# A hybrid decoder block: the last memory output in a buffer of its own, small operations in another order, and later memory triples

## The chip, the cores and the metric

The kernel runs on the 8 cores of one Trainium2 chip as one program. Each core has a matrix engine (TensorE, PE in the rows), a vector engine (VectorE, DVE), a scalar engine (ScalarE, ACT), GpSimd (POOL) and SyncE (SP), which here issues most of the transfers. Each engine runs its own instructions in order and waits on semaphores. The metric is the device time of the slowest core, in microseconds (us).

## The reference

One layer over 2048 tokens of width 1024. Cut to what matters:

```python
h = rms_norm(x, norm1_g);  z = h @ w_in              # q, k, v of attention; q, f, i, g of the recurrence
qa, ka = rms_norm per head of 64;  va                # 8 heads
for window, dilation in ((128, 1), (512, 4), (2048, 16)):
    o_b, lse_b = dilated_branch(qa, ka, va, window, dilation, slopes)
ya = sum_b softmax(lse)_b * o_b
f = lb + (1 - lb) * sigmoid(f_logit);  S_t = diag(f_t) S_{t-1} + (1 - f_t) i_t^T;  oh = S_t^T silu(qh)
y = concat(ya, rms_norm(oh) * silu(gh)) @ w_out;  x = x + y
mn = rms_norm(mem, mem_norm_g)                       # 256 memory rows
qm = rms_norm(rms_norm(x, norm2_g) @ w_mq);  km, vm = split(mn @ w_mkv);  km = rms_norm(km)
x = x + softmax(qm km^T / 16) vm @ w_mo              # 4 heads of 256
x = x + relu(rms_norm(x, norm3_g) @ w_ff1)^2 @ w_ff2
```

All in float32; each product is formed from a high and a low part of both operands (high by high, high by low, low by high), so three matrix products of 128 columns by 512 stand for one.

## The kernel before

Each core owns 256 of the 2048 tokens (two tiles of 128) and walks over the tokens ahead of it for keys, values and the state of the recurrence. Three stages follow each other, each a block with its own instruction list for every engine; all engines meet at a block's end.

**Stage 1, `project_context`** (about 0 to 445 us). Weights of the input projection come as panels of 512 columns, each in two halves of 1 MB, into `raw[:, half]`. SP issues them in `load_panel` (L356), ScalarE makes the high half from `raw` (`high_weights`, L470), VectorE the low half (`low_weights`, L619), and TensorE waits for it (`w_ready`). A slot is one tile times one panel, 24 products (L798), into one of 5 banks. Slots go in groups of four tiles (RING). Panel 0 is loaded apart from the others; panel 1 (attention queries) is used by slots 4 and 5, panel 2 from slot 6. `split_at` says in which iteration of their loops ScalarE and VectorE split each half panel. In iteration i the two engines also read the banks of the slots that are done (`at(i - 1)`, `at(i - 2)`), norm keys and queries per head (L556, L557, L735, L701), and prepare the next tile (`high_part` L463, L610). Ahead of the loop stand the squares of the core's own x rows (L448), which give their norm (`rstd`), and two small diagonal matrices (L687) from the identity matrix. For a forget slot ("f", "i" in `at`) TensorE forms suffix sums (L835, L837) in one bank, and ScalarE takes their exponential (`key_dec`, L513).

**Stage 2, `mix`** (about 448 to 598). Steps 0 to 80 in a list of 73 items, 48 of attention and 25 of turned rows, each item's parts at a fixed distance of steps; the recurrence runs beside them. Into the same steps 64 triples are put that compute `mn @ w_mkv` of the memory: triple j is three products into `mem_acc` (L1754), at the step that `fill_step(j)` gives. From `fill_step` follow also the steps of the quarter loads on SP (L1208), of their high and low halves (`halves_at`, four and three steps ahead), and of reading the 8 results (`sums_at`, one to three steps behind): ScalarE copies each result to one of two halves of `plain_out` (L1618) and stores it to `kv_mem` (L1607). The stage ends with SP waiting for both stores' semaphores (L1274, L1275).

**Stage 3, `finish`** (598 to the end). SP's queue: panels of `w_out`, `w_mq`, then gains, the memory's keys (L2045), and values (L2052). TensorE runs in order: `w_out` for both tiles and halves, then `w_mq`, scores, values, `w_mo`, and the two large products of the MLP. A half panel again goes through `raw`, a high half on ScalarE (L2133) and a low half on VectorE (L2219). VectorE adds a finished bank to x and scales it (`add`, L2242, L2244); TensorE turns the result (L2462); ScalarE and VectorE make the operand's high and low part (L2072, L2226). For the queries ScalarE sums squares, VectorE takes the mean (L2260), ScalarE a root, VectorE refines it, and ScalarE scales the turned queries (`stage_q`, L2112), which the scores (L2543) need.

## Time and profile before

| | |
|---|---|
| median of the runs | 904.43 us (903.05 and 905.82) |
| the profiled execution | 892.03 us, span 890.2 on core 3 |
| spans of the 8 cores | 874.8 to 890.2 us |
| median of the two dies, granted clock | 884.7 (0.987) and 883.4 (0.984) |
| TensorE busy | 831.5 us, 93% |
| VectorE, ScalarE, GpSimd busy | 529.1 us (59%), 445.1 us (50%), 70.9 us (8%) |

The profiled execution is 12.4 us under the median of the runs, so differences are read in the trace and set against the median. The trace is of core 3, the slowest. The page cuts the span into 40 slices of 22 us; TensorE's busy tenths and its granted clock in them are

```profile
PE   4889999899999999999979899979889999999998
PEclk9999999899999999999999999999999999999999
```

A digit below 9 in the first line is a slice in which TensorE stood still for over a tenth.

### The profile page before, as it was taken

How to read it: one execution, taken by the hardware profiler on the slowest of the kernel's cores; microseconds unless marked ns; L12 is line 12 of the kernel's file. 1: busy time of each engine (PE TensorE's matmuls, PEld its weight loads, DVE VectorE, ACT ScalarE, POOL GpSimd, SP SyncE). 2: the span in 40 equal slices, each digit the busy share in tenths (PEclk: the TensorE clock that was granted, in tenths of full speed). 3: DMA queues.
4: the chain of work that ended last, by engine and by line, in shares of the span. 5: the costliest groups of instructions: out<-in, count | busy, mean ns of one | idle time of the engine just before them, and what ended most of it. 6: DMA issues, size and time to landing. Idle time of an engine off the chain costs nothing. (4 is left out here: it accounts for less than half of the span.)

```text
span 890.2 us, 12445 instructions; the slowest of 8 cores (874.8 to 890.2 us)
## 1 busy us (share of the span) xinstructions
PE 831.5 (93%) x4570; PEld 696.1 (78%) x4570; DVE 529.1 (59%) x948; ACT 445.1 (50%) x742; POOL 70.9 (8%) x89
## 2 busy tenths in 40 slices
PE   4889999899999999999979899979889999999998
PEld 3668987788888888888868666767767898989896
DVE  5484655634774376726476689565566674646462
ACT  3573454446654566554346563653464464535350
POOL 0000100001100120200044053010000000000000
PEclk9999999899999999999999999999999999999999
DMA  7766257354443434224277586648442365555551
GB/s 215 246 209 222 95 188 238 119 182 168 123 159 115 176 143 142 95 95 160 100 184 200 156 230 217 158 181 297 154 155 95 106 218 197 190 189 190 189 189 48
DMA packets 44027, 149.85 MB, mean 168 GB/s; under 512 B 10304, under 2 KB 10688, under 8 KB 33856
## 3 DMA queue, kind: packets, MB, share of 16 engines
q1 hardware_dynamic: 37920, 138.05, 47.6%
q10 hardware_dynamic: 6048, 11.01, 3.3%
q8 instruction: 37, 0.61, 0.3%
q14 instruction: 22, 0.18, 0.1%
HBM read 135.90 MB, written 13.14 MB: 167 GB/s over the span
## 5 line engine op out<-in xcount | busy, mean ns | idle before, releaser
L2219 DVE TENSOR_TENSOR fin_w_lo<-raw,fin_w_hi 128x2048 fp32r<-128x2048 f32 x42 | 95.7, 2290 | 61.9 <-ACT fin_w_hi L2133 61.9
L2133 ACT ACTIVATE fin_w_hi<-raw 128x2048 fp32r<-128x2048 f32 x42 | 79.6, 1908 | 46.8 <-PE fin_total L2530 29.0
L798 PE MATMUL ctx_acc<-ctx_w_hi,keep_a_hi 128*128 128x512 f32 x208 | 84.1, 404 | 17.1 <-DVE ctx_w_lo L637 11.4
L619 DVE TENSOR_TENSOR ctx_w_lo<-raw,ctx_w_hi 128x2048 fp32r<-128x2048 f32 x27 | 61.8, 2291 | 58.6 <-ACT ctx_w_hi L470 58.6
L798 PE MATMUL ctx_acc<-ctx_w_hi,keep_a_lo 128*128 128x512 f32 x208 | 83.3, 401 | 0.0
L798 PE MATMUL ctx_acc<-ctx_w_lo,keep_a_hi 128*128 128x512 f32 x208 | 83.3, 401 | 0.0
L798 PE MATMUL ctx_acc<-ctx_w_hi,ctx_a_hi 128*128 128x512 f32 x200 | 78.2, 391 | 0.0
L798 PE MATMUL ctx_acc<-ctx_w_hi,ctx_a_lo 128*128 128x512 f32 x200 | 78.0, 390 | 0.0
L798 PE MATMUL ctx_acc<-ctx_w_lo,ctx_a_hi 128*128 128x512 f32 x200 | 78.0, 390 | 0.0
L2507 PE MATMUL fin_acc<-fin_a_hi,fin_w_lo 128*128 128x256 f32 x240 | 67.9, 283 | 0.0
L2507 PE MATMUL fin_acc<-fin_a_lo,fin_w_hi 128*128 128x256 f32 x240 | 67.9, 283 | 0.0
L2507 PE MATMUL fin_acc<-fin_a_hi,fin_w_hi 128*128 128x256 f32 x240 | 67.9, 283 | 0.0
L798 PEld LDWEIGHTS ctx_acc<-ctx_w_hi,keep_a_hi 128*128 128x128 f32 x208 | 39.8, 192 | 28.1 <-DVE ctx_w_lo L637 11.8
L441 POOL TENSOR_TENSOR ctx_key<-ctx_key,ctx_upper 128x512 f32<-128x512 f32 x14 | 25.1, 1791 | 349.4 <-ACT ctx_key L569 349.4
L470 ACT ACTIVATE ctx_w_hi<-raw 128x2048 fp32r<-128x2048 f32 x27 | 51.4, 1906 | 1.2 <-DMA raw<-in_w_in 1.2
L2530 PE MATMUL fin_total<-fin_w_hi,fin_u_hi 128*128 128x512 f32 x128 | 49.8, 389 | 0.0
L2530 PE MATMUL fin_total<-fin_w_lo,fin_u_hi 128*128 128x512 f32 x128 | 49.8, 389 | 0.0
L2530 PE MATMUL fin_total<-fin_w_hi,fin_u_lo 128*128 128x512 f32 x128 | 49.8, 389 | 0.0
L798 PEld LDWEIGHTS ctx_acc<-ctx_w_hi,keep_a_lo 128*128 128x128 f32 x208 | 39.8, 191 | 9.7
L798 PEld LDWEIGHTS ctx_acc<-ctx_w_lo,keep_a_hi 128*128 128x128 f32 x208 | 39.9, 192 | 9.3
L1654 ACT ACTIVATE mix_p_sb<-mix_p_sb,mix_o 128x192 f32<-128x192 f32 (+2 forms) x48 | 21.7, 453 | 50.5 <-DVE mix_o L1433 50.2
L2507 PEld LDWEIGHTS fin_acc<-fin_a_lo,fin_w_hi 128*128 128x128 f32 x240 | 46.1, 192 | 0.2
(317 smaller groups left out, 1993.2 us busy)
## 6 DMA issues: line engine op xcount, KB each, us to landing
raw<-in_w_in SPq DMA_DIRECT2D x36, 1024.0 KB, 6.0
raw<-in_w_ff SPq DMA_DIRECT2D x32, 1024.0 KB, 5.1
keep_y<-in_x_rows SPq DMA_DIRECT2D x16, 512.0 KB, 7.3
ctx_x_t<-in_x_t SPq DMA_DIRECT2D x15, 512.0 KB, 7.0
mix_m_w_raw<-in_w_mkv SPq DMA_DIRECT2D x14, 512.0 KB, 5.1
raw<-k_rows SPq DMA_DIRECT2D x23, 256.0 KB, 4.2
mix_v<-v_rows SPq DMA_DIRECT2D x20, 256.0 KB, 4.6
k_rows<-ctx_normed_out ACTq DMA_DIRECT2D x16, 256.0 KB, 2.6
```

Source lines behind the costliest of these rows:

```text
L441: pool.tensor_tensor(key[:, s.tile % RING], key[:, s.tile % RING], upper[:, HH:], ALU.mult).then_inc(key_ready, 1)
L470: act.activation(w_hi[c % 2][half], raw[:, half], ACT.Copy).then_inc(w_hi_ready[half], 1)
L619: dve.tensor_tensor(w_lo[c % 2][half], raw[:, half], w_hi[c % 2][half].bitcast(F32), ALU.subtract).then_inc(w_ready[half], 1)
L798: mm = pe.matmul(out, left, right, start=(k == 0 and j == 0), stop=(k == KT - 1 and j == 2))
L1654: act.activation(p_sb[:, x.ring, 0:x.keys], p_sb[:, x.ring, 0:x.keys], ACT.Exp, scale=-1.0, bias=o[:, HD:HD + 1], accum_out=o[:, HD + 1:HD ...
L2133: act.activation(w_hi[:, c % 2, half], raw[:, half], ACT.Copy).then_inc(w_hi_ready[half], 1)
L2219: dve.tensor_tensor(w_lo[:, c % 2, half], raw[:, half], w_hi[:, c % 2, half].bitcast(F32), ALU.subtract).then_inc(w_ready[half], 1)
L2507: mm = pe.matmul(out, left, right, start=(k == 0 and n == 0), stop=(k == KT - 1 and n == 2))
L2530: mm = pe.matmul(total[:, 2 * c + t], left, right, start=(q == 0 and k == 0 and n == 0), stop=(q == QUARTERS - 1 and k == KT - 1 and n == 2))
```

## The change

It has these parts, all in the diff below.

- Start of stage 1. SP issues the first half of panel 1 right behind the last `x_t` load, ahead of the x rows 2 and 3, and later only its second half. ScalarE makes the high half ahead of the squares of rows 2 and 3, VectorE the low half ahead of the first mean. The two diagonal matrices move into iteration 3 of VectorE's loop. The halves of panel 2 are split one iteration earlier.
- Key decay. ScalarE's exponential of the suffix sums moves from the head of an iteration to the place behind the bank's read in the iteration before.
- Triples. Of `fill_step`, triples 32 to 47 go from j + 11 to j + 13, 48 to 55 from j + 13 to j + 14, 56 to 59 to j + 15, and 60 to 63 from steps 73 to 76 all to step 76. Steps 43 and 44 have no triple any more, steps 59 and 60 have one; step 61 has none; step 76 has four, ahead of the last sums. Loads, halves, copies and stores follow.
- Memory output. `plain_out` and `mem_out` are two buffers instead of two halves of one; the second, `keep_late_out`, lives as long as the kernel. The end of stage 2 waits only for the stores from the first; stage 3 waits for those from the second ahead of its loads of keys and values.
- Stage 3. Two low halves and one high half of weight panels 2 and 3 are made behind the operations that lead to the next turn and to the scaled queries, instead of ahead of them.

```diff
         split_at = {}
-        for c in range(1, len(panels)):
+        split_at[0] = [(1, 1)]
+        for c in range(2, len(panels)):
             for half in range(2):
-                split_at.setdefault(first_slot[c - 1] + half, []).append((c, half))
+                split_at.setdefault(first_slot[c - 1] + half - (c == 2), []).append((c, half))
...
             def load_panel(c):
                 weight, column = panels[c]
-                for half in range(2):
+                for half in range(1 if c == 1 else 0, 2):
...
             load_x_t(3)
+            for q in range(2):
+                sp.wait_ge(w0_ready[q], 1)
+            weight, column = panels[1]
+            sp.dma_start(raw[:, 0], io[f"w_{weight}"][column, :, 0]).then_inc(raw_landed[0], 16)
             load_x(2)
             load_x(3)
             load_panel(1)
...
             high_part(3)
+            high_weights(1, 0)
             square(2)
             square(3)
...
-                s = at(i - 2, "i")
-                if s:
-
-                    j = s.of_kind
-                    act.wait_ge(suffix_full, j + 1)
-
-                    act.wait_ge(gain_full, max(j - 1, 0))
-                    functions(LOG_EXP)
-                    act.activation(key_dec[:, j % 2], suffix[:], ACT.Exp).then_inc(decay_ready, 1)
                 for c, half in split_at.get(i, []):
                     high_weights(c, half)
...
+                s = at(i - 1, "i")
+                if s:
+
+                    j = s.of_kind
+                    act.wait_ge(suffix_full, j + 1)
+
+                    act.wait_ge(gain_full, max(j - 1, 0))
+                    functions(LOG_EXP)
+                    act.activation(key_dec[:, j % 2], suffix[:], ACT.Exp).then_inc(decay_ready, 1)
                 for n in squared_at.get(i, []):
                     square(n)
...
             for n in range(1, RING):
                 gain_and_low(n)
+            low_weights(1, 0)
             dve.wait_ge(gains_landed, 32)
             make_mean(0)
             make_rstd(0)
-            dve.wait_ge(ident_landed, 16)
-            dve.wait_ge(rstd_ready, 1)
-            for t in range(OWN_TILES):
-                dve.tensor_scalar(diag[:, t], ident[:], rstd[:, t:t + 1], None, ALU.mult).then_inc(diag_ready, 1)
             for i in range(NS + LAG + 1):
                 make_bounds(i - 4)
                 for c, half in split_at.get(i, []):
                     low_weights(c, half)
+                if i == RING - 1:
+                    dve.wait_ge(ident_landed, 16)
+                    dve.wait_ge(rstd_ready, 1)
+                    for t in range(OWN_TILES):
+                        dve.tensor_scalar(diag[:, t], ident[:], rstd[:, t:t + 1], None, ALU.mult).then_inc(diag_ready, 1)
...
         return 7 + 2 * (j - FIRST_TRIPLES)
-    return j + (11 if j < 48 else 13)
+    if j < 60:
+        return j + (11 if j < 32 else 13 if j < 48 else 14 if j < 56 else 15)
+    return 76
...
-            for s in range(2):
-                sp.wait_ge(mem_stored[s], 16 * 2 * MEM_TILES)
+            sp.wait_ge(mem_stored[0], 16 * 2 * MEM_TILES)
...
                         act.wait_ge(mem_read, e + 1)
-                        act.dma_start(mem_rows(e), mem_out[:, e % 2]).then_inc(mem_stored[e % 2], 16)
+                        act.dma_start(mem_rows(e), mem_out[e % 2][:]).then_inc(mem_stored[e % 2], 16)
...
             for m in range(MEM_TILES):
+                sp.wait_ge(ahead["mem_stored"][1], 16 * MEM_TILES)
                 sp.dma_start(k_in[:, m], io["kv_mem"][m * P:(m + 1) * P, 0:D]).then_inc(const_landed, 16)
...
             for m in range(MEM_TILES):
+                sp.wait_ge(ahead["mem_stored"][1], 16 * 2 * MEM_TILES)
                 sp.dma_start(v_in[:, m], io["kv_mem"][m * P:(m + 1) * P, D:2 * D]).then_inc(mem_landed, 16)
...
             read_q(0, 0)
-            high_weights(3, (0,))
             first_q_scale(0, 0)
             stage_q(0, 0)
+            high_weights(3, (0,))
             high_weights(3, (1,))
...
                 low_part("x1", t, 0)
-            low_weights(2, (0,))
             add(0, 1, 0)
             low_part("x1", 0, 1)
+            low_weights(2, (0,))
             add(0, 1, 1)
             low_weights(2, (1,))
...
-            low_weights(3, (0,))
             start_q_scale(0, 0)
             finish_q_scale(0, 0)
+            low_weights(3, (0,))
             low_weights(3, (1,))
...
-            keep["plain_out"] = mixing.enter_context(nc.sbuf_tensor("keep_plain_out", [P, 2, BANK], F32))
+            keep["plain_out"] = [mixing.enter_context(nc.sbuf_tensor("keep_plain_out", [P, BANK], F32)), late_out]
```

How the instructions stand, at three places. First VectorE at the start of stage 1, where the low halves (`w_lo`) of panel 1 stand among the x rows' statistics (`ctx_mean`, `keep_rstd`) and the diagonal matrices (written to `ctx_log_f`); before:

```order
19 L54 TENSOR_TENSOR keep_rstd<-keep_rstd,ctx_scratch 128x4
20 L632 TENSOR_SCALAR ctx_minus_rstd<-keep_rstd 128x4
21 L687 TENSOR_SCALAR ctx_log_f<-ident_sb,keep_rstd 128x128 x2
22 L619 TENSOR_TENSOR keep_w_lo<-raw,keep_w_hi 128x2048
23 L732 TENSOR_REDUCE ctx_head_mean<-ctx_squares 128x8
24 L735 TENSOR_SCALAR ctx_head_mean<-ctx_head_mean 128x8
25 L619 TENSOR_TENSOR ctx_w_lo<-raw,ctx_w_hi 128x2048
```

and after:

```order
14 L616 TENSOR_TENSOR ctx_a_lo<-ctx_x_t,ctx_a_hi 128x8x128
15 L625 TENSOR_TENSOR keep_w_lo<-raw,keep_w_hi 128x2048
16 L631 TENSOR_SCALAR ctx_mean<-ctx_sumsq 128x4
...
21 L638 TENSOR_SCALAR ctx_minus_rstd<-keep_rstd 128x4
22 L625 TENSOR_TENSOR ctx_w_lo<-raw,ctx_w_hi 128x2048
23 L740 TENSOR_REDUCE ctx_head_mean<-ctx_squares 128x8
24 L743 TENSOR_SCALAR ctx_head_mean<-ctx_head_mean 128x8
```

The first low half moved ahead of the statistics, the second ahead of the first slot's mean, and the diagonal matrices are gone from this place.

Next ScalarE in stage 1 around the first exponential of the suffix sums (`ctx_key_dec<-ctx_suffix`), where `ctx_a_hi` is the next tile's operand and `ctx_w_hi` the high half of a panel; before:

```order
102 L548 ACTIVATE ctx_log_hi<-ctx_log_f 128x512
103 L582 ACTIVATE ctx_forget<-ctx_acc,keep_rstd 128x512
104 L463 ACTIVATE ctx_a_hi<-ctx_x_t 128x8x128
105 L513 ACTIVATE ctx_key_dec<-ctx_suffix 128x512
106 L470 ACTIVATE ctx_w_hi<-raw 128x2048
```

and after:

```order
102 L545 ACTIVATE ctx_log_hi<-ctx_log_f 128x512
103 L579 ACTIVATE ctx_forget<-ctx_acc,keep_rstd 128x512
104 L598 ACTIVATE ctx_key_dec<-ctx_suffix 128x512
105 L468 ACTIVATE ctx_a_hi<-ctx_x_t 128x8x128
106 L475 ACTIVATE ctx_w_hi<-raw 128x2048
```

The exponential moved ahead of the operand of the next tile.

Last VectorE in stage 3, from the low half of panel 2 on (`fin_w_lo`), with the sums (`fin_x`), the scaled rows that TensorE turns (`fin_xg`) and the operand's low part (`fin_a_lo`), and further down the queries' mean (`fin_q_mean`) and scale; before:

```order
734 L2226 TENSOR_TENSOR fin_a_lo<-fin_turn,fin_a_hi 128x4x128 x2
735 L2219 TENSOR_TENSOR fin_w_lo<-raw,fin_w_hi 128x2048
736 L2242 TENSOR_TENSOR fin_x<-fin_acc,fin_x 128x512
737 L2244 TENSOR_TENSOR fin_xg<-fin_x,fin_g_rep 128x512
738 L2226 TENSOR_TENSOR fin_a_lo<-fin_turn,fin_a_hi 128x4x128
...
758 L2219 TENSOR_TENSOR fin_w_lo<-raw,fin_w_hi 128x2048
759 L2260 TENSOR_SCALAR fin_q_mean<-fin_q_sumsq 128x2
...
764 L2268 TENSOR_SCALAR fin_q_scale<-fin_q_scale,fin_rstd 128x2
765 L2219 TENSOR_TENSOR fin_w_lo<-raw,fin_w_hi 128x2048
```

and after:

```order
734 L2237 TENSOR_TENSOR fin_a_lo<-fin_turn,fin_a_hi 128x4x128 x2
735 L2253 TENSOR_TENSOR fin_x<-fin_acc,fin_x 128x512
736 L2255 TENSOR_TENSOR fin_xg<-fin_x,fin_g_rep 128x512
737 L2237 TENSOR_TENSOR fin_a_lo<-fin_turn,fin_a_hi 128x4x128
738 L2230 TENSOR_TENSOR fin_w_lo<-raw,fin_w_hi 128x2048
...
758 L2271 TENSOR_SCALAR fin_q_mean<-fin_q_sumsq 128x2
...
763 L2279 TENSOR_SCALAR fin_q_scale<-fin_q_scale,fin_rstd 128x2
764 L2230 TENSOR_TENSOR fin_w_lo<-raw,fin_w_hi 128x2048 x2
```

The low half of panel 2 moved behind a sum and a low part, and that of panel 3 behind the queries' scale.

## Rows read from the trace of the kernel before

**Rows 1.** Page, part 1: busy us (share of the span) and instructions of TensorE

```profile
PE 831.5 (93%) x4570; PEld 696.1 (78%) x4570; DVE 529.1 (59%) x948; ACT 445.1 (50%) x742; POOL 70.9 (8%) x89
```

**Rows 2.** Windows of core 3: stretch, us, busy of each engine, PEclk, DMA share, GB/s

```profile
41.00:44.00 3.00, 2.56 (x6) 2.08 (x7) 2.96 (x4) 1.62 (x4) 0.00 (x0) 0.53 0.57 141
44.00:61.00 17.00, 13.30 (x55) 10.08 (x54) 13.60 (x32) 11.55 (x21) 0.00 (x0) 0.98 0.66 202
158.50:164.20 5.70, 5.70 (x14) 4.55 (x15) 4.60 (x6) 5.34 (x7) 0.00 (x0) 0.51 0.10 22
562.00:587.30 25.30, 23.76 (x159) 20.30 (x158) 16.28 (x77) 18.98 (x57) 1.28 (x1) 1.00 0.78 242
```

**Rows 3.** Timeline, TensorE: start, duration, line, tiles, idle before and its releaser

```profile
41.44 0.79 PE L798 MATMUL ctx_acc<-keep_w_hi,keep_a_hi 128*128 128x512 f32 x1 [3.77 <-DVE keep_w_lo L619]
...
56.25 0.47 PE L798 MATMUL ctx_acc<-ctx_w_hi,keep_a_hi 128*128 128x512 f32 x1 [1.99 <-DVE ctx_w_lo L619]
...
61.19 0.50 PE L798 MATMUL ctx_acc<-ctx_w_hi,keep_a_hi 128*128 128x512 f32 x1 [1.90 <-DVE ctx_w_lo L619]
```

**Rows 4.** Timeline, issues on SP at the start of stage 1

```profile
20.87 0.33 SPq L337 DMA_DIRECT2D ctx_x_t<-in_x_t  x1
...
25.60 0.85 SPq L356 DMA_DIRECT2D raw<-in_w_in  x2
```

**Rows 5.** Timeline, ScalarE, at the start of stage 1

```profile
30.65 1.06 ACT L448 ACTIVATE keep_y<-keep_y 128x1024 f32<-128x1024 f32 x1 [1.75 <-DMA keep_y<-in_x_rows]
...
34.24 1.92 ACT L470 ACTIVATE keep_w_hi<-raw 128x2048 fp32r<-128x2048 f32 x1 [1.68 <-DMA raw<-in_w_in]
...
38.50 1.91 ACT L470 ACTIVATE ctx_w_hi<-raw 128x2048 fp32r<-128x2048 f32 x1 [1.20 <-DMA raw<-in_w_in]
```

**Rows 6.** Timeline, VectorE, at the start of stage 1

```profile
38.70 0.48 DVE L687 TENSOR_SCALAR ctx_log_f<-ident_sb,keep_rstd 128x128 f32<-128x128 f32 x2 [5.07 <-DMA ident_sb<-in_ident]
...
42.09 2.28 DVE L619 TENSOR_TENSOR ctx_w_lo<-raw,ctx_w_hi 128x2048 fp32r<-128x2048 f32 x1
```

**Rows 7.** Timeline, TensorE, the first product after the halt near 155

```profile
158.50 0.77 PE L835 MATMUL ctx_suffix<-ctx_log_hi,ctx_upto_r 128*128 128x512 f32 x1 [3.24 <-ACT ctx_key_dec L513]
```

**Rows 8.** Timeline, ScalarE, around the same halt

```profile
154.83 0.67 ACT L582 ACTIVATE ctx_forget<-ctx_acc,keep_rstd 128x512 f32<-128x512 f32 x1
...
157.78 0.58 ACT L513 ACTIVATE ctx_key_dec<-ctx_suffix 128x512 f32<-128x512 f32 x1
```

**Rows 9.** Timeline, VectorE, around the same halt

```profile
154.96 0.69 DVE L758 TENSOR_TENSOR ctx_log_lo<-ctx_log_f,ctx_log_hi 128x512 fp32r<-128x512 f32 x1
```

**Rows 10.** Timeline, TensorE, triple 32 at step 43 of stage 2

```profile
533.73 0.50 PE L1754 MATMUL mix_mem_acc<-keep_w_hi,keep_a_hi 128*128 128x512 f32 x1 [0.77 <-ACT keep_plain_out L1618]
```

**Rows 11.** Timeline, issues on SP in stage 2

```profile
571.67 0.35 SPq L1208 DMA_DIRECT2D mix_m_w_raw<-in_w_mkv  x1
573.87 0.33 SPq L1202 DMA_DIRECT2D mix_bias<-in_bias  x1
```

**Rows 12.** Timeline, the last issue on ScalarE's queue in stage 2

```profile
593.92 0.33 ACTq L1607 DMA_DIRECT2D kv_mem<-keep_plain_out  x1
```

**Rows 13.** Waits on SP, 590 to 600: us in total, times, longest

```profile
SPq L1275 <- DMA kv_mem<-keep_plain_out: 16.8, 2, 15.6
```

**Rows 14.** Timeline, TensorE, two halts in stage 3

```profile
628.83 1.09 PE L2462 MATMUL fin_turn<-ident_sb,fin_xg 128*128 128x128 f32 x4 [3.47 <-DVE fin_xg L2244]
...
649.71 1.10 PE L2543 MATMUL fin_total<-fin_k_t,fin_q_t 128*128 128x256 f32 x4 [2.60 <-issue]
```

**Rows 15.** Timeline, VectorE, ahead of these halts

```profile
625.06 2.29 DVE L2219 TENSOR_TENSOR fin_w_lo<-raw,fin_w_hi 128x2048 fp32r<-128x2048 f32 x1 [1.11 <-ACT fin_w_hi L2133]
...
630.58 0.69 DVE L2226 TENSOR_TENSOR fin_a_lo<-fin_turn,fin_a_hi 128x512 fp32r<-128x512 f32 x1 [1.90 <-ACT fin_a_hi L2072]
633.58 0.69 DVE L2242 TENSOR_TENSOR fin_x<-fin_acc,fin_x 128x512 f32<-128x512 f32 x1 [2.31 <-PE fin_acc L2507]
...
648.49 0.16 DVE L2260 TENSOR_SCALAR fin_q_mean<-fin_q_sumsq 128x2 f32<-128x2 f32 x1
```

More of the change, by code:

```diff
@@ L560, in _ @@
                         act.wait_ge(plain_stored[j % 2], 16 * (j // 2))
-                        act.activation(plain_out[:, j % 2], bank, ACT.Copy, scale=scale).then_inc(rows_read, 1)
+                        act.activation(plain_out[j % 2][:], bank, ACT.Copy, scale=scale).then_inc(rows_read, 1)
                         act.wait_ge(rows_read, s.read + 1)
-                        act.dma_start(destination(s), plain_out[:, j % 2]).then_inc(plain_stored[j % 2], 16)
+                        act.dma_start(destination(s), plain_out[j % 2][:]).then_inc(plain_stored[j % 2], 16)
                     elif s.kind == "f rows":
@@ L1007, in mix @@
         key_squared = sem("key_squared")
-        mem_stored = [sem(f"mem_stored{s}") for s in range(2)]
+        mem_stored = ahead["mem_stored"]
         rows_landed = ahead["rows"]
@@ L1382, in memory @@
                         newton(dve, mem_chain, 4 * e, key_rstd[:, e], key_mean[:, e], mem_scratch[:])
-                        two = mem_out[:, e % 2].rearrange("p (h c) -> p h c", h=2)
+                        two = mem_out[e % 2][:].rearrange("p (h c) -> p h c", h=2)
                         dve.tensor_tensor(two, two, key_rstd[:, e].unsqueeze(2).broadcast_to([P, 2, MEM]), ALU.mult
@@ L1606, in memory @@
                         act.wait_ge(mem_read, e + 1)
-                        act.dma_start(mem_rows(e), mem_out[:, e % 2]).then_inc(mem_stored[e % 2], 16)
+                        act.dma_start(mem_rows(e), mem_out[e % 2][:]).then_inc(mem_stored[e % 2], 16)
                 for e in sums_at(s, 1):
@@ L2647, in decoder_layer @@
         ident = sb("ident_sb", [P, P])
+        late_out = sb("keep_late_out", [P, BANK])
         y = sb("keep_y", [P, OWN_TILES, D])
@@ L2654, in decoder_layer @@
                      rows=[nc.alloc_semaphore(f"rows_landed{s}") for s in range(4)],
+                     mem_stored=[nc.alloc_semaphore(f"mem_stored{s}") for s in range(2)],
                      gains=nc.alloc_semaphore("gains_landed"), mask=nc.alloc_semaphore("mask_landed"), bias4=nc.alloc_semaphore("bias4_landed"),
```

4 lines of the change are left out of this document (2 added, 2 removed).

## The prediction

> **What bounds the kernel now.** I read the page first: TensorE is busy 93% of the span [rows 1], so nothing that another engine does faster can help except where TensorE stands still, and work taken off TensorE is not part of this change. Then I listed, by the timeline, every halt of TensorE over 0.1 us next to the edited places, and read the granted clock of the stretch behind each in a table by windows. The reader is to see two things there. A halt costs its own length, and a long one costs again: after the halt of 3.77 us that ends at 41.44 [rows 3] the window 41 to 44 has a mean granted clock of 0.53, and after the one of 3.24 us that ends at 158.50 [rows 7] the window 158.5 to 164.2 has 0.51, while 44 to 61 has 0.98 [rows 2], although TensorE is idle for 17.00 − 13.30 = 3.7 us in it, in short halts. 0.5 is the 1.2 GHz level, 1.0 the 2.4 GHz level. A 128x512 product takes 13.30/55 = 0.24 us of TensorE at full clock [rows 2]. Last I looked at what the two block ends wait for.
>
> The sum is made against the profiled execution (span 890.2, time 892.0); the median of the runs is 904.4, so a saving of x us is set at 904.4 − x.
>
> **Start of the first stage.** Panel 1 of the weights comes in two halves of 1 MB, and SP issued both at 25.60, behind the last x_t load (20.87) and ahead of the last two x rows [rows 4]. ScalarE read the last x rows at 30.65, half 0 at 34.24 and half 1 at 38.50, waiting for the transfer each time [rows 5]. On VectorE two small scalings (0.48 us each) stood ahead of the low half and waited until 38.70 for the identity matrix [rows 6]; the low half came behind them and ended where TensorE, done at 41.44 − 3.77 = 37.67, went on [rows 3]. After: half 0 is issued right behind the x_t load, at about 21.3, and no longer stands behind two x rows of 0.5 MB each. Two raw landings in a row are 38.50 − 34.24 = 4.3 us apart, so half 0 lands between 28 (one such gap behind the x_t load, which itself is used from about 25) and 30.65 (where the last x rows landed, the same 1 MB later in the queue). With 1.92 for the high half and 2.28 for the low half [rows 5, 6] it is ready between 32.2 and 34.9: TensorE goes on at 37.67 in either case, and the scalings are covered by its 11.6 us (48 x 0.24) on two slots. So the halt of 3.77 goes, and with it the half clock behind it, 3.0 x (1 − 0.53) = 1.4 us. The x rows slip behind the raw half, by up to 4.3 us, to about 35; their statistics are then ready about 37, one reader's place later than now, and five banks cover that.
>
> What is late next: half 1 (landing 36 to 38.5, low half ready at 40.6 to 42.7), then panel 2. Its split stood behind the third slot's norm and now stands behind the second's. These norms are a chain between ScalarE and VectorE. Its pace: the low half of panel 1, half 1, ended at 42.09 + 2.28 = 44.4 [rows 6], that of panel 2, half 0, at 56.25, where TensorE's wait for it ended [rows 3]; between them lie three norms and one low half, so a norm takes (11.85 − 2.28)/3 = 3.2. Now: 40.6, the first slot's mean, which falls behind it (0.9), two norms (6.4) and the low half make 50.2; TensorE wants it at 37.67 + 11.6 = 49.3. Half 1 follows 61.19 − 56.25 = 4.9 later, as before, at 55.1 to 55.4; TensorE reached that point at 61.19 [rows 3]. Gain 61.2 − 55.4 = **5.8 us**. Bounds: 3.0, if half 1 still lands at 38.5 and the chain starts 2.1 us later; 8.9, if all of 3.77 + 1.4 + 3.7 goes. From here to 155 TensorE is fed without a halt over 0.1 us, so this is kept.
>
> **The decay of the keys.** TensorE's suffix products waited until 158.50 for the exponential that frees their bank (key_dec, L513) [rows 7]. ScalarE ran it at 157.78, but was free for it at 154.83 + 0.67 = 155.5: in between it waited for the a_hi operand of the next tile, which stood ahead [rows 8]. Moved up, it ends at 155.5 + 0.58 = 156.0. The suffix products also need the low part, 154.96 + 0.69 = 155.65 [rows 9]. TensorE goes on at 156.05, having stood 0.8 us instead of 3.24: **2.45**, and the half clock behind it should go too, 5.7 x (1 − 0.51) = 2.8; I take **2.65**, since a little may be left. Sum 5.1. Bounds 2.4 (the clock falls all the same) and 5.5. The a_hi operand slips by 0.6; its tile is not used for many slots.
>
> The rule of the Trainium skill here is that of its page "TensorE: Matmul & The Clock Gate", section "HAM oscillation": each gap long enough brings back the half rate, and the return to full rate is paid again at every one. By it the clock terms (1.4 and 2.8) go with the gaps; were the drop due to something else, both sums would lose them, and the total below would be 9.3 in place of 13.4. The trace agrees as far as it goes (0.53 and 0.51 against 0.98).
>
> **The memory products in the second stage.** Each of the 64 triples is three 128x512 products, 0.7 us. Two leave steps 43 and 44, where one of them waited 0.77 us for its bank [rows 10], for steps 59 and 60, where TensorE has more attention work beside them. Steps 61 to 72 then run two places later in the list, and the last four stand ahead of the last sums. In 562 to 587.3 TensorE is busy 23.76 of 25.3 us [rows 2]: a triple moved inside this stretch is not hidden, it only changes place, so the total of its work stays. I put 1.5 us of gain in the steps near 43 and 1.4 near 61. But the tail gives it back: the four triples need the low halves of the last quarter, which VectorE makes only between the two last joins, so the last sums move by about 0.7 us only, and now two copies of 0.69 follow them, where one did. The awaited transfer is again issued near 593.9, where the last one was [rows 12], 3.1 us to landing at 597.0, and SP's wait for these two is what ended the stage [rows 13]. The buffer that outlives the stage saves the wait for the second transfer only, and that is now one issue later than the first. Net **0**, between a gain of 2 and a loss of 1.5.
>
> **The third stage.** At its first turn VectorE made a low half of the next weights (625.06 to 627.3) ahead of the sum that TensorE's transposition needs, and TensorE stood 3.47 us until 628.83 [rows 14, 15]. After: the sum starts when TensorE's bank is full, 628.83 − 3.47 = 625.4, two operations of 0.69 follow, the turn starts at 626.9. The low half now stands behind the low part of the operand (630.58 before, so 628.7 to 629.3) and ends at 631.6, where the product that needs it started at about 633.5 (the sum that waits for the bank before it) [rows 15]: **2.0**, part of the halt coming back as a new one of about 1 us. Further on TensorE stood 2.60 until 649.71 [rows 14] for the scaled queries: their mean ran at 648.49 [rows 15] behind a high and a low half, 1.9 and 2.3 us, so it could have run at 644.3. Both halves now stand behind the queries. The scores can then start as TensorE comes free, 647.1 − 2.0 = 645.1; but the high half starts at 643.6 (644.3 − 2.0, and 1.2 from the mean to the scores as before), the low half ends at 643.6 + 1.9 + 2.3 = 647.8, and the products behind the scores, which began about 0.8 behind 649.71, wait for it. That is 2.7 in all; I take **2.5**, since the next weights' load is now freed later. Bounds 1 and 6.1 (3.47 + 2.60). The wait on the late memory transfer ahead of the key and value loads is met long before (597.0).
>
> **Sum.** 5.8 + 5.1 + 0 + 2.5 = 13.4 us, 1.5%: the profiled 892.0 becomes 878.6, the median 904.4 becomes **891.0**.
>
> **Rivals.**
> 1. *The start gives its gain back.* The x rows, now behind the raw half, may land behind half 1 too, at 38.5; statistics are then ready at about 40.5, every slot's norm runs 3 to 4 us later than assumed, and panel 2 is as late as before. For it: the transfers of 20 to 38 follow each other without a pause, as each landing above was waited for [rows 5]. Against: the x rows are issued ahead of half 1. It decides from a landing after about 36.5. Then this part gives about 1.5, the sum 9.1, the time 895.3.
> 2. *The clock stays down after the short halts.* TensorE still stands 0.8 us at 155 and about 1 us at 50 and 53; if these were enough for the 1.2 GHz level, 2.65 and up to 1.4 come back, and the time is 895. Against it: the clock of 0.98 in 44 to 61 [rows 2].
> 3. *The third stage moves its waits only.* If the low half that the products behind the scores wait for costs all that was won, the sum is 10.9, the time 893.5. For it: ScalarE and VectorE take 4.2 us for a pair of halves whatever the order.
> 4. *More goes:* if VectorE and ScalarE keep up with panel 2, and the later triples give 2 us, the sum is 5.8 + 3.1 + 2 more, 18.5 and the time 886.
> 5. *Slower than before.* SP issues in order, and in the second stage a load of a memory quarter (571.67) stands ahead of a bias load (573.87) [rows 11]. A quarter's load waits until the low half two quarters back is made, and that is now up to two steps later. If the bias loads come to stand behind it, each attention step waits up to a step's length, 25.3 us over some 14 steps [rows 2] or 1.8 us; from eight such steps on the kernel is slower than before, with ten it takes 909, and 2% slower needs 18. Against it: the load is moved later by the same number of steps as what frees its buffer. One or two such steps would give 893 to 895.
>
> **Chances.** My forecast 0.52; rivals 1, 2 and 3 together 0.27 (0.12, 0.08, 0.07); rival 4 0.15; rival 5 in full 0.02; a remainder 0.04 for losses I don't see. A measurement of this kernel tells about 2%, 18 us, from no change; faster by that much needs 886.3, which only the upper end of rival 4 reaches: 0.12. Slower than 922.5: 0.02. Within: 0.86. The range takes in the low bounds (3.0 + 2.4 − 1.5 + 1 = 4.9 saved, 899.5) and most of the high ones (8.9 + 5.5 + 2 + 6.1 = 22.5, 882): 883 to 900.
>
> **What would show it.** Right: no halt of TensorE near 37.7; its clock near 1.0 there; short halts at about 50 and 53; slot 6's second half at 55 to 56; at 155 a halt under 1 us and no half clock; the next stage starting 11 us earlier than 598.5; the turn of the third stage without a long halt and a halt of 2 us behind the scores. Wrong: the statistics of the x rows late, or bias loads late at steps 60 to 76, or the stage's end waiting for something that is now behind the burst.

## The result, and the profile after

| | before | changed |
|---|---|---|
| first comparison, median of all executions | 905.7 us (10) | 894.3 us (11) |
| first comparison, ratio | | 0.9743 (0.9703 to 0.9782) |
| run `after_again`, ratio | | 0.9864 (0.9846 to 0.9882) |
| the same run, mean of its undisturbed executions | 892.5 us (17) | 880.7 us (4) |

The change made the kernel faster. The first ratio gives 0.9743 x 904.4 = 881.2 us, under the forecast range of 883 to 900; the second gives 892.1, inside it, where 891.0 was forecast. They differ because in many executions two or more cores show a mean granted clock near 0.95 over the whole span, with which the kernel before takes about 905 us instead of 892 to 895: the nine executions of before that the first ratio counts took 901 to 908 us (their clocks are not on record), the five of the changed kernel had no such core (mean 881.4), and "undisturbed" below means that no core's mean clock is under 0.965.

The changed kernel's own trace of the first comparison has four cores near 0.957, so I read that of `after_again` (the same program; time 882.2, cores 869.6 to 880.4). Its page, the parts that answer to [rows 1]:

```profile
span 880.4 us, 12444 instructions; the slowest of 8 cores (869.6 to 880.4 us)
PE 832.5 (95%) x4570; PEld 696.2 (79%) x4570; DVE 527.8 (60%) x948; ACT 444.8 (51%) x742; POOL 68.2 (8%) x89
```

TensorE is busy for 832.5 us, as before (831.5); what went is standing still. The windows of core 3 (stretch, us, busy of each engine, PEclk, DMA share, GB/s), against [rows 2]:

```profile
37.00:44.00 7.00, 7.00 (x33) 5.71 (x32) 4.08 (x8) 4.69 (x7) 0.00 (x0) 1.00 0.96 310
44.00:56.00 12.00, 10.12 (x43) 7.59 (x41) 10.02 (x21) 8.54 (x15) 0.00 (x0) 1.00 0.65 248
56.00:66.00 10.00, 9.81 (x44) 8.04 (x45) 8.87 (x18) 7.63 (x14) 0.00 (x0) 1.00 0.77 274
148.00:154.00 6.00, 5.39 (x24) 4.11 (x24) 4.29 (x4) 5.17 (x7) 0.00 (x0) 1.00 0.00 0
```

From 37 to 44 TensorE runs without a gap at full clock, where it had stood 3.77 us and then run at 0.53. The start on the same core, TensorE against [rows 3], ScalarE against [rows 5], VectorE against [rows 6]:

```profile
51.49 0.47 PE L806 MATMUL ctx_acc<-ctx_w_hi,keep_a_hi 128*128 128x512 f32 x1 [0.41 <-DVE ctx_w_lo L625]
...
56.19 0.50 PE L806 MATMUL ctx_acc<-ctx_w_hi,keep_a_hi 128*128 128x512 f32 x1 [1.66 <-DVE ctx_w_lo L625]
```

```profile
30.66 1.92 ACT L475 ACTIVATE keep_w_hi<-raw 128x2048 fp32r<-128x2048 f32 x1 [1.79 <-DMA raw<-in_w_in]
...
34.01 1.07 ACT L453 ACTIVATE keep_y<-keep_y 128x1024 f32<-128x1024 f32 x1 [0.40 <-DMA keep_y<-in_x_rows]
...
37.22 1.92 ACT L475 ACTIVATE ctx_w_hi<-raw 128x2048 fp32r<-128x2048 f32 x1 [1.31 <-DMA raw<-in_w_in]
```

```profile
32.61 2.29 DVE L625 TENSOR_TENSOR keep_w_lo<-raw,keep_w_hi 128x2048 fp32r<-128x2048 f32 x1 [2.48 <-ACT keep_w_hi L475]
...
49.05 2.29 DVE L625 TENSOR_TENSOR ctx_w_lo<-raw,ctx_w_hi 128x2048 fp32r<-128x2048 f32 x1 [1.01 <-ACT ctx_w_hi L475]
```

Half 0 landed at 30.66, the upper of the two bounds; the last x rows at 34.0, ahead of half 1 at 37.2, so rival 1 did not happen. Two halts are left, 0.41 ending at 51.49 and 1.66 ending at 56.19; the forecast had their ends at 50.2 and at 55.1 to 55.4. The halt near 155 against [rows 7, 8] (TensorE, then ScalarE), and the two in stage 3 against [rows 14, 15] (VectorE, then TensorE):

```profile
149.08 0.47 PE L843 MATMUL ctx_suffix<-ctx_log_hi,ctx_upto_r 128*128 128x512 f32 x1 [0.61 <-ACT ctx_key_dec L598]
```

```profile
145.63 1.06 ACT L468 ACTIVATE ctx_a_hi<-ctx_x_t 128x1024 fp32r<-128x1024 f32 x1 [4.45 <-DVE ctx_x_t L612]
...
148.35 0.59 ACT L598 ACTIVATE ctx_key_dec<-ctx_suffix 128x512 f32<-128x512 f32 x1
149.77 1.06 ACT L468 ACTIVATE ctx_a_hi<-ctx_x_t 128x1024 fp32r<-128x1024 f32 x1 [0.83 <-DVE ctx_x_t L612]
```

```profile
619.30 0.69 DVE L2237 TENSOR_TENSOR fin_a_lo<-fin_turn,fin_a_hi 128x512 fp32r<-128x512 f32 x1 [1.44 <-ACT fin_a_hi L2083]
619.91 2.28 DVE L2230 TENSOR_TENSOR fin_w_lo<-raw,fin_w_hi 128x2048 fp32r<-128x2048 f32 x1
...
636.46 4.49 DVE L2230 TENSOR_TENSOR fin_w_lo<-raw,fin_w_hi 128x2048 fp32r<-128x2048 f32 x2 [1.20 <-ACT fin_w_hi L2144]
```

```profile
622.34 0.47 PE L2518 MATMUL fin_acc<-fin_w_hi,fin_a_hi 128*128 128x512 f32 x1 [0.95 <-DVE fin_w_lo L2230]
...
638.90 0.47 PE L2518 MATMUL fin_acc<-fin_w_hi,fin_a_hi 128*128 128x512 f32 x1 [1.90 <-DVE fin_w_lo L2230]
```

In stage 3 TensorE's halts of 3.47 and 2.60 became 0.95 and 1.90, each behind the low half that was moved.

Per stage, the mean over cores in the traces (stage 2 starts with its first turn on TensorE, stage 3 with its own; cores under a clock of 0.95 in stage 1 left out where there are such). "Lost" is, for 24 to 80 us, the halts and, second, TensorE's busy time times one minus the granted clock. The letters in the names stand for the parts, as said in the next section:

| trace | stage 1 | stage 2 | stage 3 | lost, 24 to 80 |
|---|---|---|---|---|
| before | 443.2 | 149.0 | 291.5 | 6.5 + 2.6 |
| `after_again` | 434.4 | 152.5 | 288.9 | 2.5 + 0.2 |
| `a_only` | 436.9 | 149.1 | 292.2 | 2.8 + 0.0 |
| `a_first` | 440.0 | 148.7 | 291.8 | 4.6 + 1.9 |
| `b_only` | 441.8 | 148.7 | 292.3 | 7.0 + 2.5 |
| `cd_only` | 446.0 | 150.9 | 292.4 | |
| `e_only` | 445.0 | 148.9 | 287.9 | 6.7 + 3.3 |
| `bcde` | 440.8 | 151.2 | 289.0 | 6.4 + 3.1 |
| `acde` | 436.7 | 149.4 | 287.9 | 3.1 + 0.1 |
| `after_pair` | 435.0 | 151.5 | 288.4 | 2.8 + 0.8 |
| `abde_pair` | 436.4 | 148.5 | 288.7 | 3.0 + 0.8 |

### The profile page after: what moved, and what is told of

Its sections match the earlier page's. It is cut to its first block and busy times, and to the rows that moved or that the text cites. A ratio compares the mean times of both kernels' runs of the same rounds, so it can differ in the third digit from the quotient of the medians.

```text
span 894.6 us, 12444 instructions; the slowest of 8 cores (869.1 to 894.6 us)
## 1 busy us (share of the span) xinstructions
PE 848.2 (95%) x4570; PEld 712.7 (80%) x4570; DVE 528.7 (59%) x948; ACT 445.4 (50%) x742; POOL 68.3 (8%) x89
## 5 line engine op out<-in xcount | busy, mean ns | idle before, releaser
L806 PE MATMUL ctx_acc<-ctx_w_hi,keep_a_hi 128*128 128x512 f32 x208 | 85.9, 413 | 14.3 <-DVE ctx_w_lo L643 10.9
L806 PE MATMUL ctx_acc<-ctx_w_hi,ctx_a_hi 128*128 128x512 f32 x200 | 80.9, 404 | 0.0
L806 PE MATMUL ctx_acc<-ctx_w_hi,ctx_a_lo 128*128 128x512 f32 x200 | 80.8, 404 | 0.0
L806 PE MATMUL ctx_acc<-ctx_w_lo,ctx_a_hi 128*128 128x512 f32 x200 | 80.7, 403 | 0.0
L2518 PEld LDWEIGHTS fin_acc<-fin_a_hi,fin_w_hi 128*128 128x128 f32 x240 | 46.0, 192 | 0.7 <-ACT fin_z L2208 0.6
```

What stands on the lines that cost most here:

```text
L806: mm = pe.matmul(out, left, right, start=(k == 0 and j == 0), stop=(k == KT - 1 and j == 2))
L2518: mm = pe.matmul(out, left, right, start=(k == 0 and n == 0), stop=(k == KT - 1 and n == 2))
```

## The experiments

Below A is the new start of stage 1, B the moved exponential, C the triples' steps, D the second buffer with its waits, E stage 3's order. A time given as "undisturbed" is the mean of such executions, against those of before on the same chip; where nothing else is said, a difference of two such means has a standard error of about 1 us.

**Each part alone.** The edit of `a_only`, `b_only`, `cd_only` and `e_only` is that part of the diff above and nothing else.

> The kernel before with the new start of stage 1 alone: the first half of panel 1 issued and split early, panel 2 split an iteration earlier, the diagonal matrices later. Theory 1 (the prediction's sum; the gain beyond it lies in another part): 5.8 us faster, ratio 0.994, the halt of 3.8 us at 41 gone and slot 6's second half at 55 to 56 in place of 61. Theory 2 (the time is that of the slowest core, and the start is where cores differ): 12 to 20 us faster, ratio 0.978 to 0.987, because on the slowest core the halts of the start, and the halt near 155 that follows from them, are longer than in the profiled execution; the spread of the cores' spans shrinks.

Ratio 0.9861 (0.9793 to 0.993). Undisturbed 886.0 against 894.8, 8.8 us; stage 1 is 6.2 us shorter on the mean core and 7.5 on the slowest (448.3 to 440.8). Between the two theories, nearer to the first, but half as much again as the 5.8.

> The kernel before with the exponential of the suffix sums moved ahead of the next tile's operand, alone. Theory 1: 5.1 us faster, ratio 0.994, the halt of 3.2 us near 155 becomes 0.8 and the clock behind it stays at 1.0. Theory 2: 3 to 6 us faster on the cores that were late at the start, nothing on those that were early (in the profile of before two of the cores show no such halt).

Ratio 0.9943 (0.9887 to 1.0); undisturbed 3.2 us. The halt near 155 did not go on every core. On core 5 of this trace TensorE and, ahead of it, ScalarE and VectorE:

```profile
158.97 0.59 PE L835 MATMUL ctx_suffix<-ctx_log_hi,ctx_upto_r 128*128 128x512 f32 x1 [2.26 <-ACT ctx_key_dec L592]
```

```profile
155.53 1.06 ACT L463 ACTIVATE ctx_a_hi<-ctx_x_t 128x1024 fp32r<-128x1024 f32 x1 [5.73 <-DVE ctx_x_t L606]
...
158.24 0.59 ACT L592 ACTIVATE ctx_key_dec<-ctx_suffix 128x512 f32<-128x512 f32 x1
```

```profile
154.27 1.23 DVE L606 TENSOR_TENSOR ctx_x_t<-ctx_x_t,ctx_gains 128x1024 f32<-128x1024 f32 x1 [4.32 <-DMA ctx_x_t<-in_x_t]
```

The halt begins one link further up than I had looked: an x_t tile lands late, its operand is made late, and the logarithm, the read and the exponential all stand behind that operand on ScalarE. Moving the exponential takes out the last link, 2.3 us of whatever there is. The three cores that still halt between 140 and 170 lose 0.9 to 2.3 us there, the other five nothing; before, seven of the eight did, with 0.5 to 3.4.

> The kernel before with the later memory triples and the memory output's second buffer, alone. Theory 1: 0 us, ratio 1.000, stage 2 as long as before within 1 us. Theory 2: 2 to 3 us slower, ratio 1.003, since undisturbed cores of the changed kernel show stage 2 longer by 0.5 to 4 us than those of before. If instead it is over 5 us faster, the missing gain lies here.

Ratio 1.005 (0.9993 to 1.0108); undisturbed 897.1 against 894.8, 2.3 us slower with a standard error of 1.5. By itself this is not clear of noise; for C the side-by-side runs at the end of this section are.

> The kernel before with the three halves of stage 3 moved, alone. Theory 1: 2.5 us faster, ratio 0.997, halts of 3.5 and 2.6 us replaced by two of about 1 and 2. Theory 2: 3 us faster as well (undisturbed cores of the changed kernel show stage 3 some 3 us shorter), so this run tells only whether the size is right. Over 5 us would mean that the clock behind these halts counts more than I put.

Ratio 0.9981 (0.9932 to 1.003); undisturbed 3.9 us faster, and stage 3 is 3.6 us shorter in the trace (291.5 to 287.9). The two agree; the ratio alone would not show it.

**Each part left out.** `after_again` is the changed kernel, `abe`, `acde` and `bcde` lack C and D, B, and A. All four ran on one chip.

> The changed kernel as it is, beside the kernel before on the same chip and in the same rounds. Theory 3 (formed from the single parts: start 6 to 9 us, decay 1 to 2, stage 2 longer by 2 to 5, stage 3 shorter by 3 to 4): 11 to 14 us faster, ratio 0.985 to 0.988; the first measured ratio of 0.974 then held executions of before that were slower for reasons outside the kernel. Rival: 0.974 again, and then the parts help each other by some 10 us.

0.9864 (0.9846 to 0.9882), 11.8 us. The parts alone add up to 8.8 + 3.2 − 2.3 + 3.9 = 13.6, so they do not help each other. The 0.9743 was not seen again; the closest was 0.9813, on a chip where 12 of 17 executions of before had a core under 0.965.

> The changed kernel without the later triples and without the second buffer of the memory output: start, decay and stage 3 only. Theory 3: stage 2 back at 148.3 to 149 us, so 2 us faster than the whole change on every core and about 0.983 of before. The prediction's sum (that part is worth 0): same as the whole change. If it is slower than the whole change, the triples help only once stage 1 is shorter.

0.9848 (0.9822 to 0.9875), undisturbed 878.7 (two executions), 2 us under the whole change. As theory 3 says, but the intervals overlap. In its trace four cores show a clock of 0.81 through stage 2; on the other four stage 2 takes 148.8 us.

> The changed kernel with the exponential of the suffix sums at its old place. The prediction: 5.1 us slower than the whole change. Theory 3: 1 to 2.5 us slower; the halt near 150 is back with 1.4 to 3.5 us on every core, as with the start alone, but without the half clock behind it on most.

0.9911 (0.9895 to 0.9926), undisturbed 884.2: B is worth 3.5 us in the whole. The halt near 150 is back on six cores, 0.3 to 4.0 us. Stage 2 takes only 149.4 us in this trace, though it has the later triples; the other traces with them have 150.9 to 152.5, but for 149.5 in `after_wout` below.

> The changed kernel with the old start of stage 1. The prediction: 5.8 us slower than the whole change. Theory 2 (the start sets the slowest core): 8 to 12 us slower, stage 1 from 437 to 448 us by core as before in place of 432 to 438, and the halt near 155 of about 2 us on the cores whose x_t tile lands late.

1.0 (0.9964 to 1.0036), but this ratio also counts executions of 897 to 900 us with cores at 0.95; undisturbed 889.2, 3.3 us under before: A is worth 8.5 us. The mean core of the undisturbed executions went from 881.3 to 874.1, 7.2.

**What costs in stage 2, and D alone.**

```diff
             sp.wait_ge(out_ready, OWN_TILES)
+            sp.wait_ge(bias1_landed[1], 48)
             for q in range(4):
```

> The changed kernel with one wait more: SP issues the first panel of the output weights in stage 2 (2 MB in four transfers) only once the last bias tile has landed. On cores of the changed kernel VectorE stood up to 3.4 us near step 70 for that tile, which took 8.7 us to land beside those 2 MB, and TensorE's clock fell behind it. Theory 4 (the later triples cost time because steps 60 to 71 now run ahead of their bias tiles): stage 2 shorter by 1 to 3 us on the cores that stood, ratio 0.983 to 0.985 in place of 0.986. Rival (the tiles are late because they are issued late, whatever is behind them): no change, 0.986; if the weights come too late for stage 3, slower.

0.9894 (0.986 to 0.9927), undisturbed 884.3 (standard error 1.5). Stage 2 is 149.5 in the trace, 2 to 3 us under that of the changed kernel, and VectorE's longest wait ended by a bias tile is 0 to 1.9 us by core, where it was 2.0 to 3.6 in `after_again`. So the 2 MB have a part in the late tiles. The time did not follow. In the profiled execution late weights are not the reason: on cores 0 and 1, whose stage 3 took 294 and 292 us, the granted clock is 0.81 from 836 to 876, while their halts in stage 3 (10.4 and 11.2 us) are no longer than those of `after_again` (10.0 to 12.7). What this wait is worth with the full clock stays open.

> The changed kernel with the old steps of the triples, but with the second buffer of the memory output and its later waits. Theory 4: like the kernel without both (0.985), so the buffer brings nothing (the stage's end waits for the last but one store as long as for the last) and the triples' new steps cost 1 to 2 us. Rival: the buffer gains 1 us (0.9835), since stage 3 starts one store earlier.

0.9858 (0.9835 to 0.9881), stage 2 at 148.3. Against `abe` (0.9848, on another chip) the buffer shows no gain in the time. The traces show a small one that I had overlooked: TensorE's halt at the end of stage 2 is 4.36 us on the mean core here, 4.34 in `abde_pair`, and 4.9 to 5.1 in every version without the buffer, 4.8 us at the least on any of their cores. With the later triples it is gone (5.0 to 5.4).

**The start in two steps.** `after_p2late` puts panel 2's split back into its old iterations; `a_first` is A without that step on the kernel before, `a_p2` only that step:

```diff
-                split_at.setdefault(first_slot[c - 1] + half - (c == 2), []).append((c, half))
+                split_at.setdefault(first_slot[c - 1] + half, []).append((c, half))
```

> The changed kernel with the halves of panel 2 split in their old iterations; the early half of panel 1 stays. The prediction's working: of the start's gain about 4 us come from the halt near 37 and its half clock, the rest (2 us, at most 3.7) from panel 2, so 2 to 4 us slower than the whole change, ratio 0.989 to 0.991. Rival: the start's gain of 12 us lies mostly in panel 2 following earlier, and this run loses 6 us or more (0.993 or over).

0.9945 (0.9924 to 0.9965), undisturbed 888.9 against 881.1 for `abde` on the same chip, 7.8 us slower. A part of that is C (below), some 2 to 4; the rest, 4 to 6, is panel 2. Stage 1 alone is 3.0 us longer on the mean core of the trace (439.9 against 436.9). Neither my figure of 2 nor the rival's 6 and over is met cleanly.

> The kernel before with only the first step of the new start: the first half of panel 1 issued and split early, panel 2 split in its old iterations. The prediction's working: the halt near 37 and its half clock go (3.8 + 1.4), 4 to 5 us faster, 0.995. Theory 5 (each of the two steps removes one halt, and both are needed, since what TensorE gains at the first it gives back while it waits for panel 2): 1 to 3 us faster, 0.997 to 0.999, with halts of 4 us or more and half clock near 50 to 60.

0.9947 (0.9854 to 1.004), undisturbed 1.9 us faster. The traces tell more: of 9.1 us lost between 24 and 80, 6.5 stay. Core 3 shows where; the halt at 37 is gone, and

```profile
53.16 0.47 PE L806 MATMUL ctx_acc<-ctx_w_hi,keep_a_hi 128*128 128x512 f32 x1 [3.21 <-DVE ctx_w_lo L625]
...
58.09 0.50 PE L806 MATMUL ctx_acc<-ctx_w_hi,keep_a_hi 128*128 128x512 f32 x1 [1.89 <-DVE ctx_w_lo L625]
```

```profile
58.00:66.00 8.00, 7.92 (x29) 6.39 (x30) 7.69 (x16) 3.81 (x7) 0.00 (x0) 0.79 0.86 257
```

TensorE came to panel 2 at 49.95 instead of 54.26, waited 3.21 us for it instead of 1.99, and ran at half clock behind the second halt, as before. So a good part of what the first step gains is given back, as theory 5 says.

> The kernel before with only panel 2 split one iteration earlier. Theory 5: the halt near 37 stays, those near 50 and 60 get shorter or go, 2 to 5 us faster, 0.995 to 0.998. Rival: without the early half of panel 1 the splits of panel 2 stand ahead of work that panel 1's slots need, and nothing is gained.

One undisturbed execution, 888.3 against 891.7, and stage 1 at 439.4 on six cores, 3.8 us shorter. Either step alone is worth 2 to 4 us, both 8.5; but in stage 1 of the traces the steps alone give 3.1 and 3.8 us and both together 6.2 (`a_only`), so that the two are worth more together than apart is not shown.

> The new start and the moved exponential, nothing else. By the sums of halts and lost clock in the traces (24 to 80: 9.1 us a core before, 2.6 after; 140 to 170: 2.6 before, 0.3 after) 9 us faster, ratio 0.990; if the slowest core gains more than the mean core, 10 to 11 us, 0.988.

One undisturbed execution, 883.0 against 891.7: 8.7 us, the 9 of the halts and clocks.

> The whole change again, as the reference for the three above on the same chip: 12 us faster, 0.9864 as before. If it is nearer to 0.974, the chip decides the size, and the others must be read against it.

0.9841 (0.9713 to 0.997), undisturbed 881.7 (two), 10 us.

**A change beyond it.** `abde_xt` is `abde` with

```diff
+                for n in late[:1]:
+                    load_x_t(n)
                 if i in first_slot and first_slot.index(i) + 2 < len(panels):
                     load_panel(first_slot.index(i) + 2)
-                for n in late:
+                for n in late[1:]:
                     load_x_t(n)
```

> The kernel of the run abde with one order more: SP issues the first of the two late x_t tiles of each group ahead of the next panel instead of behind it. The halt near 150 is what is left of a chain that begins with VectorE's wait for that tile; where the exponential was moved it stands 0 to 1.1 us. Theory: that halt is gone on all cores, 0 to 1 us faster than abde on the slowest core, no more. Rival: the panel's half, now behind the tile, comes late and costs 2 us.

0.9897 (0.9874 to 0.992), undisturbed 885.3, 4 us slower than `abde`. The halt near 150 is gone on all eight cores, as forecast, and it pays nothing, since little of it was left; where the 4 us went is open (the mean core lost 1.5, the slowest 4; in the traces stage 1 is as long as in `abde`, and stage 2 is 1.2 us longer on the mean core, most of it on cores 6 and 7).

**The triples, side by side.** `after_pair` is the whole change, `abde_pair` the same with `fill_step` as before, on one chip.

> The whole change, beside the next kernel on one chip. Theory 4 (the later triples cost in stage 2): stage 2 at 151 to 152.5 us on the mean core, ratio 0.986 to 0.987.

> The whole change with the triples at their old steps. Theory 4: stage 2 at 148.3 to 149.4 us, and 1 to 3 us faster than the whole change, ratio 0.983 to 0.985. The prediction (worth 0): the same ratio within 0.001; then what the trace shows in stage 2 is not paid by the slowest core.

0.9813 (0.9768 to 0.9859) and 0.9801 (0.9766 to 0.9836); undisturbed 883.7 (six) and 879.5 (four), 4.2 us apart, with standard errors of 0.7 and 0.5. Stage 2 is 151.5 against 148.5. About 2 of these 3.0 us lie in the steps. Core 6 of `after_pair` shows how; VectorE's wait, the issues on SP, and what TensorE waited for:

```profile
DVE mix_a_gate L1441 <- DMA mix_bias<-in_bias: 3.1, 1, 3.1
```

```profile
561.22 0.35 SPq L1218 DMA_DIRECT2D mix_m_w_raw<-in_w_mkv  x1
561.61 1.07 SPq L1212 DMA_DIRECT2D mix_bias<-in_bias  x1
564.57 0.80 SPq L1275 DMA_DIRECT2D mix_k_t<-branch  x2
565.41 1.87 SPq L1275 DMA_DIRECT2D mix_v<-branch  x2
```

```profile
570.25 0.06 DVE L1441 MEMSET mix_a_gate<- 1x1 f32 x1 [3.07 <-DMA mix_bias<-in_bias]
```

```profile
571.79 0.41 PE L1772 MATMUL mix_pt<-ident_sb,mix_p_sb 128*128 128x128 f32 x2 [1.79 <-ACT mix_pt_sb L1657]
```

The steps without a triple run faster than their bias tile arrives: 512 KB of memory weights are issued 0.4 us ahead of it, four tiles of `branch` behind it, and it is used 8.6 us after its issue. Such a tile is not slower than with the old steps, it is needed earlier: from issue to landing the eight of them take 6.7 us in the median on this core and 5.6 in `abde_pair`, where one takes 10.6 us on core 1 and VectorE still waits at most 2.5 us for any. On core 1 of `after_again` the same wait was 3.4 us on VectorE and 2.22 on TensorE, and the clock fell (0.79 in 570 to 574 and 0.78 in 574 to 578, where `abde_pair` has 1.00):

```profile
572.63 0.66 PE L1772 MATMUL mix_pt<-ident_sb,mix_p_sb 128*128 128x128 f32 x2 [2.22 <-ACT mix_pt_sb L1657]
```

```profile
570.00:574.00 4.00, 1.78 (x10) 1.48 (x9) 2.80 (x13) 1.93 (x7) 1.04 (x1) 0.79 0.91 295
574.00:578.00 4.00, 3.89 (x22) 3.49 (x21) 3.79 (x14) 1.73 (x6) 0.00 (x0) 0.78 0.15 59
```

The remaining 1 us of the 3.0 lies at the end of stage 2, where TensorE's halt ahead of stage 3 is 5.3 us on the mean core and 4.3 with the old steps. Core 6 of `after_pair` and of `abde_pair`:

```profile
590.53 1.94 PE L2473 MATMUL fin_turn<-ident_sb,keep_y 128*128 128x128 f32 x8 [6.33 <-PEq L942]
```

```profile
587.61 1.94 PE L2471 MATMUL fin_turn<-ident_sb,keep_y 128*128 128x128 f32 x8 [4.33 <-PEq L940]
```

`abde`, the change with the triples at their old steps, is the fastest version I found: on this chip 18.3 us under before in undisturbed executions (897.8), 12.6 on the chip of the run `abde` (893.7 to 881.1).

## Why the prediction was right or wrong

The sum was close and the time was not.

- **The baseline failed.** "A saving of x us is set at 904.4 − x" took the median of two executions for the level of the kernel that I had traced at 892.0. I named the 12 us between them and did not ask what they were. They are cores at a clock near 0.95, as the 29 executions of before beside the first four runs show: 12 undisturbed ones average 894.8, and 12 of the other 17 lie between 904 and 909. The last section shows such cores at work. The two executions that gave 904.4 have no clocks on record, so for them it is an inference from their times. The forecast for the traced level, 878.6, met 880.7. The first comparison set five undisturbed executions of the changed kernel, mean 881.4, against nine of before with a mean of 904.7, and 881.4/904.7 is its 0.974: a gap of 23 us, of which some 12 are the clock and the rest is the change.
- **Start of stage 1: 5.8 forecast, 8.5 to 8.8 measured.** The chain was right link by link: half 0 at 30.66, half 1's low half ready at 39.17 + 2.29 = 41.5 (40.6), panel 2's first low half at 49.05 + 2.29 = 51.3 (50.2), the second halt's end at 56.19 (55.4). The term that was mis-sized is the half clock: I left out the one behind the old halts of 1.99 and 1.90. My window ended at 61.00 and showed 0.98, while core 3 of before has 0.66 in 61 to 66,

```profile
61.00:66.00 5.00, 4.81 (x17) 3.88 (x17) 4.83 (x10) 3.61 (x7) 0.00 (x0) 0.66 0.74 238
```

  which is 4.81 x 0.34 = 1.6 us. With it 5.0 + 1.6 = 6.6 and the 0.8 by which this core's start runs later in the new trace (the x_t load is issued at 21.63 for 20.87, and TensorE's last wait ahead of 37 us ends at 21.66 for 20.90) make 7.4. Counted directly, the halts and lost clock of core 3 between 24 and 80 went from 10.9 us to 2.8, by 8.1, and those of the mean core from 9.1 to 2.8, by 6.3. I had weighed the two steps 5.2 to 2; alone they are worth about the same, 2 to 3 and 3 to 4, since the first brings a longer wait for panel 2, as `a_first` shows.
- **Decay of the keys: 5.1 forecast, 3.2 to 3.5 measured.** The size was that of core 3 (3.24 and 2.8 us of clock). On the mean core of before the halt and its clock come to 2.5, and the time is set by the slowest core of each execution, not always a late one. The cause lies one link further up, at an x_t tile's landing. Of rival 2 nothing was seen on this core: behind the halts of 0.41, 0.61 and 1.66 the clock stayed at 1.00. Other traces show it in part. On core 0 of `abde_pair` a single halt of 1.82 us was followed by

```profile
43.00:48.00 5.00, 5.00 (x16) 3.94 (x15) 3.48 (x14) 2.92 (x8) 0.00 (x0) 0.66 0.80 281
```

  which costs 5.00 x 0.34 = 1.7 us, while on core 3 of `a_p2` the clock stayed at 1.00 behind one of 1.90. So halts of nearly 2 us can bring the half clock and need not.
- **Memory triples: 0 forecast, 2 to 4 us slower.** The terms of the gain near step 43 were right (the wait of [rows 10] is gone), but the tail was taken as TensorE's alone. Rival 5 named the place, a quarter's load ahead of a bias load, and priced one such step at 1.8 us; in `after_pair` the longest such wait of VectorE is 0.7 to 3.8 us on seven of the eight cores. Its chance of 0.02 was for eight such steps; that one or two would come was priced (893 to 895) but had no chance of its own. The end of stage 2 went about as worked out: with the later triples the second buffer saves nothing there, and with the old steps it saves 0.5 us or a little more.
- **Stage 3: 2.5 forecast, 3.6 to 3.9 measured.** Both new waits came as worked out (0.95 for about 1, 1.90 for 2). The two halts went from 6.07 to 2.85 us, 3.2 where I had 2.7. In `e_only` they fell by 3.3 on the mean core and TensorE's loss to the clock in this stage by 0.5, from 5.3 to 4.8. I took 2.5 for 2.7 out of caution that no row supported, and left the clock out.

5.8 + 5.1 + 0 + 2.5 = 13.4 stands against 8.6 + 3.4 − 3 + 3.8 = 12.8, and 11.8 for the whole: two terms too small, two too large, so that the sum came close is in part luck. On core 3, from which it was worked out, stage 1 went from 448.3 to 436.4, by 11.9 us where 10.9 were forecast; stage 2 grew by 4.2 where nothing was, and stage 3 fell by 2.1 where 2.5 was.

## What to carry to other kernels

Before a saving is set against a median, see whether the median and the trace are of the same kind of execution: list the clock of every core, and compare only like with like. When a halt of TensorE is priced, read the granted clock in windows that reach some us beyond the last halt of the stretch, and look at all cores for its size, since the page shows the slowest core, whose halts can be well over the mean (near 155, 3.24 us against 1.75). Work taken away from steps that TensorE sets brings the transfers of those steps into view; look there for the next wait.

## What was not expected of the hardware

Between its two levels (0.5 and 1.0) TensorE's granted clock has a third value here, 0.81, in which it can stay for a long time while TensorE never stands still. This is what the cores with a mean near 0.95 are. In the first trace of the changed kernel cores 2, 3, 6 and 7 have 0.81 from 26 to about 186 us and 1.00 behind it; their stage 1 takes 451.3 us on average, that of the other four 435.3. Core 3 and, over the same stretch, core 0:

```profile
26.00:180.00 154.00, 154.00 (x692) 132.70 (x691) 92.99 (x147) 78.10 (x111) 4.04 (x2) 0.81 0.54 180
```

```profile
26.00:180.00 154.00, 153.23 (x772) 128.96 (x771) 97.95 (x155) 85.39 (x122) 4.05 (x2) 1.00 0.60 195
```

The same stretch is at 0.81 on two cores each in the traces of `cd_only` (but for a few us at half clock near 42; their stage 1 takes 457.4 us, that of the others 446.0), `a_p2`, `ab` and `after_ref`; in `abe` it is stage 2, on four cores. So a core that goes through it takes 11 to 18 us longer for that stage, which is about the gap between the two levels of the kernel before. That kernel has no trace with such a core, so for it this is an inference.

On one chip, that of `abde` and `after_wout`, shorter stretches of it lie in the undisturbed executions too. Core 2 of `after_wout`:

```profile
26.00:54.00 28.00, 28.00 (x108) 23.32 (x107) 19.69 (x42) 18.70 (x30) 0.00 (x0) 0.81 0.80 260
```

Six of the eight cores of this trace lost 5.2 to 7.8 us in 24 to 80 this way, while their halts came to 0 to 1.3 us.

The Trainium skill tells on its page "TensorE: Matmul & The Clock Gate", section "Seeing it yourself", of a peak-current limiter that takes a whole die to 13/16 of the clock (0.8125) once a third core of it runs dense products, and holds it there while the load lasts. The number agrees. The rest does not agree with these traces: cores 2 and 3 were at 0.81 while cores 0 and 1 of the same die ran the same products at 1.00, and ten of the twenty traces have no stretch at 0.81 on any core. What sets it off here, and whether a start with fewer halts brings it on more often, no run shows.
